# Delta-net, last pair of heads: shares of the output projection placed ahead of the inverse

## The diff under test

The ten half-shares keep their order. (0,0) goes from level 1 to ahead of the key transposes, with the waits that it needs; (1,0) goes from level 3 to between `KQ` and the first inverse step. Level 1 has none; levels 2 to 6 have (0,1), (1,1), (2,0), (2,1), (3,0); `ws` has (3,1), `u2` has (4,0), and only (4,1) stays at the chain's end.

```diff
             def chain(p):
                 q, more = p + 1, p + 1 < PAIRS
+                if not more:
+                    pe.wait_ge(s["oz_made"], PAIRS - 2)
+                    pe.wait_ge(s["wout_in"], 16)
+                    pe.wait_ge(s["logs2"], 4 * PAIRS)
+                    share(0, 0)
                 for a in range(2):
                     pe.wait_ge(s["kT_made"], 2 * p + a + 1)
...
                 fill(p, "KQ")
+                if not more:
+                    share(1, 0)
...
                     fill(p, n, (1,))
-                    if not more:
-                        i, half = divmod(n - 1, 2)
-                        if n == 1:
-                            pe.wait_ge(s["oz_made"], PAIRS - 2)
-                            pe.wait_ge(s["wout_in"], 16)
-                            pe.wait_ge(s["logs2"], 4 * PAIRS)
-                        elif n == 2:
+                    if not more and n > 1:
+                        i, half = ((0, 1), (1, 1), (2, 0), (2, 1), (3, 0))[n - 2]
+                        if n == 2:
                             pe.wait_ge(s["oz_made"], PAIRS - 1)
-                        elif n == 5:
-                            pe.wait_ge(s["part_kept"], 1)
+                        elif half == 0:
+                            pe.wait_ge(s["part_kept"], i - 1)
                         last = share(i, half)
...
                 fill(p, "ws")
                 if not more:
-                    pe.wait_ge(s["part_kept"], 2)
-                    share(3, 0)
+                    share(3, 1)
...
                 fill(p, "u2")
                 if not more:
-                    share(3, 1)
+                    pe.wait_ge(s["part_kept"], 3)
+                    share(4, 0)
...
                 else:
-                    pe.wait_ge(s["part_kept"], 3)
-                    share(4, 0)
                     share(4, 1)
```

## What the kernel has to compute

```python
def step(S, inp):
    qc, kc, vc, bc, gc = inp
    ...
    kk = jnp.einsum('bhik,bhjk->bhij', kc, kc)
    lmat = jnp.where(strict, bc[..., :, None] * kk * decay, 0.0)
    rhs = jnp.concatenate([bc[..., None] * vc, (bc * jnp.exp(G))[..., None] * kc], axis=-1)
    sol = lax.linalg.triangular_solve(lmat + eye, rhs, left_side=True, lower=True, unit_diagonal=True)
    u = sol[..., :DV] - jnp.einsum('bhck,bhkv->bhcv', sol[..., DV:], S)
    ...
o = rms_norm(o, onorm) * jax.nn.silu(z.astype(F32))
return o.reshape(B, L, GDN_VW).astype(xn.dtype) @ w_out, new_buf, s_new
```

## Where the time went without the edit

| | |
|---|---|
| time, median of 3 runs | 1546.99 us (1545.23 to 1548.07) |
| the profiled execution: time; span | 1544.02 us; 1542.2 us |
| TensorE busy | 1482.3 us (96%) |
| VectorE busy; ScalarE busy | 637.3 us (41%); 294.6 us (19%) |
| delta-net's last pair on TensorE, key transposes to the last `out_part` | 277.46 to about 356 us of the span |
| granted TensorE clock, mean | 0.991 |

### Profiler output for the unedited kernel

How to read it: one execution, slowest core, us unless ns; L and a number is a source line. 1 busy time by engine, 2 the same in 40 slices (tenths; PEclk the granted TensorE clock), 3 DMA queues, 4 the chain that set the end, 5 groups by cost and what they waited for, 6 DMA issues and landing times. The chain is left out here.

```text
span 1542.2 us, 20390 instructions
## 1 busy us (share of the span) xinstructions
PE 1482.3 (96%) x7763; PEld 746.2 (48%) x7763; DVE 637.3 (41%) x1656; ACT 294.6 (19%) x753; POOL 74.7 (5%) x123
## 2 busy tenths in 40 slices
PE   9999999899999999989989999899999999999995
PEld 8787878567333333333333435667333333333332
DVE  3666565535343332422425245644332342423324
ACT  2524242423001000000002003523101010010101
POOL 0101010100000000000000000000000000000000
PEclk9999999999999999999999999999999999999998
DMA  6432320539999999999999135794999999999993
GB/s 213 151 114 74 114 74 3 208 130 372 382 428 431 430 429 430 430 431 426 426 427 394 73 140 185 270 370 170 393 428 430 431 429 431 431 430 425 426 426 159
DMA packets 101489, 484.54 MB, mean 314 GB/s; under 512 B 16395, under 2 KB 51119, under 8 KB 67619
## 3 DMA queue, kind: packets, MB, share of 16 engines
q1 hardware_dynamic: 97090, 479.04, 76.5%
q0 software_dynamic: 4320, 4.42, 0.8%
HBM read 483.77 MB, written 10.97 MB: 321 GB/s over the span
## 5 line engine op out<-in xcount | busy, mean ns | idle before, releaser
L2460 PE MATMUL moe_ps_gate<-slots,moe_xrT 128*64 128x512 f32 x1024 | 229.5, 599 | 13.1 <-DMA slots<-in_w_gate_e_dram 13.1
L2460 PE MATMUL moe_ps_up<-slots,moe_xrT 128*64 128x512 f32 x1024 | 226.7, 595 | 0.0
L2487 PE MATMUL moe_ps_y<-slots,router_inputs 128*64 128x512 f32 x960 | 212.6, 595 | 0.0
L2333 DVE TENSOR_TENSOR resid<-resid,moe_ps_x 128x512 f32<-128x512 f32 x60 | 41.2, 687 | 258.8 <-PE moe_ps_x L2503 258.8
L2460 PEld LDWEIGHTS moe_ps_up<-slots,moe_xrT 128*64 128x64 f32 x1024 | 71.4, 137 | 150.7 <-issue 138.5
L2460 PEld LDWEIGHTS moe_ps_gate<-slots,moe_xrT 128*64 128x64 f32 x1024 | 73.1, 137 | 143.1 <-issue 142.0
L907 PE MATMUL gdn_bank<-gdn_xT,slots 128*128 128x288 f32 x512 | 136.3, 410 | 0.7 <-ACT slots L455 0.7
L2487 PEld LDWEIGHTS moe_ps_y<-slots,router_inputs 128*64 128x64 f32 x960 | 66.3, 137 | 124.9 <-issue 124.6
L2124 ACT ACTIVATE moe_xrT<-moe_ps_x,router_inputs 128x128 f32<-128x128 f32 x128 | 36.6, 368 | 379.2 <-PE moe_ps_x L2441 363.6
L907 PEld LDWEIGHTS gdn_bank<-gdn_xT,slots 128*128 128x128 f32 x512 | 92.5, 190 | 23.0 <-issue 1.8
L2302 DVE TENSOR_TENSOR router_inputs<-router_inputs,moe_ps_up 128x512 f32<-128x512 f32 x32 | 22.0, 688 | 195.2 <-PE moe_ps_up L2460 195.2
(11 more groups left out here) (508 smaller groups left out, 1847.0 us busy)
## 6 DMA issues: line engine op xcount, KB each, us to landing
slots<-in_w_gate_e_dram SPq DMA_DIRECT2D x40, 2048.0 KB, 24.7
slots<-in_w_up_e_dram SPq DMA_DIRECT2D x40, 2048.0 KB, 26.0
slots<-in_w_down_e_dram SPq DMA_DIRECT2D x40, 2048.0 KB, 27.8
slots<-in_w_gate_e_dram SPq DMA_DIRECT2D x48, 1024.0 KB, 26.5
slots<-in_w_up_e_dram SPq DMA_DIRECT2D x48, 1024.0 KB, 26.7
slots<-in_w_down_e_dram SPq DMA_DIRECT2D x48, 1024.0 KB, 26.2
slots<-in_w_in_a_dram SPq DMA_DIRECT2D x16, 1024.0 KB, 5.6
slots<-in_w_kv_dram SPq DMA_DIRECT2D x4, 2048.0 KB, 20.3
```

The costliest lines, as they stand in the source:

```text
L2333: V.tensor_tensor(half, half, banks[i][:, :], ALU.add).then_inc(s["summed"], 1)
L2460: last = T.matmul(ps[64 * e:64 * e + 64, :], xgT[:, k, 64 * e:64 * e + 64], slots[:, slot[2 * n + e], 512 * k:512 * k + 512], start=(k == ...
L2487: last = T.matmul(ps_y[64 * e:64 * e + 64, h, :], hidT[:, k, 64 * e:64 * e + 64], slots[:, slot[4 + e], 1024 * k + 512 * h:1024 * k + 512 ...
```

## Expected

TensorE was taken to set the pace in the last pair: about 3.5 us later at level 2, about 1.4 regained at the end, net about 2 us later, giving 1549.0 us (1545.8 to 1552.0).

## Timing with the edit

New time over old: 1.0055, so slower.

The changed kernel takes 1556.14 us in the median (1553.62 to 1557.45) against 1546.99 before; the ratio is 1.0055, with an interval of 1.0042 to 1.0068. It is slower by 8.5 us by the ratio and 9.2 by the medians. The profiled execution took 1556.14 us, with a span of 1554.3 against 1542.2. The profiled execution of the kernel before, at 1544.02 us, is faster than its median, so the two traces differ by 12.1 us.

The account below looks back on a forecast made before the run.

Parts of the forecast that it names:

- The wait for w_out: Front of the last pair: TensorE stands behind w_out, landing at 282.2, so the key transposes come 4.8 us later.
- The first share: Ahead of the key transposes: the moved share (0,0) adds 2.7 to 3.9 us, by the clock.
- about 3.4 us of waits ahead of level 1: Between the small steps: the later start and second share cover these waits, 1.90 for the decode inverse among them; less 3.4.
- less 3.9 for level 1's share: Level 1 of the inverse: losing its share takes 3.9 us off the sum at the front.
- the levels after it have one share each as before: Levels after level 1: one share each as before, so about 3.5 us later at level 2 stands.
- 1.4 us were to be saved: End of the pair: one decode share moves into the recurrence, so the heads' outputs come about 1.4 us sooner.
- the forecast's sum of about +2: Hand-over to the expert layer: the net is about 2 us later, and nearly all of it stays.
- the strongest way to a slower end: Front and closing products: after longer waits both run partly at the lower clock, for about 1552 us; slower had 0.34.

## Review

### Why the prediction was wrong

The forecast was 1549.0 us (1545.8 to 1552.0), within 0.2% of the kernel before; the change took 1556.14 against 1546.99. The main cause has two parts. The first share of the output projection now stands in TensorE's order ahead of the key transposes and needs w_out, whose load lands only at 282.2, while the gap that it was to fill ends at 277.5. That wait was foreseen. What followed from it was not: behind a second wait of 2.05 us, ahead of the decode block (the small triangular matrix of the sample tokens), TensorE ran levels 1 and 2 of the inverse at a granted clock of 0.50 for 13.4 us, and this is the larger part of the loss. With products that compute nothing in that second wait alone, the kernel took 1549.89 us.

The place is shown by two runs: with the first share alone moved the kernel took 1557.51 us (ratio 1.0078, 1.0062 to 1.0094); with it alone put back, and all else of the change kept, 1544.68 (0.9994, 0.9984 to 1.0004).

The account, from the traces, in us: how much longer each stretch of the last pair lasts than before, with the change, and with the change and both of TensorE's waits filled by products that compute nothing. The first and last rows are times from the start of the span, the others lengths.

| stretch on TensorE | before | change | difference | waits filled | difference |
|---|---|---|---|---|---|
| start of the key transposes | 277.46 | 286.95 | +9.49 | 284.56 | +7.10 |
| key transposes to level 1 | 10.24 | 9.62 | -0.62 | 10.27 | +0.03 |
| level 1 | 8.34 | 7.28 | -1.06 | 4.18 | -4.16 |
| level 2 | 7.33 | 9.90 | +2.57 | 7.33 | 0.00 |
| level 3 to the closing products | 44.56 | 43.62 | -0.94 | 43.61 | -0.95 |
| sum: start of the closing products | 347.93 | 357.37 | +9.44 | 349.95 | +2.02 |

The two traces differ by 12.1 us in span: 9.44 up to the closing products, 1.70 in them, and the rest in later layers that the change does not touch.

- The wait for w_out was to make the transposes 4.8 us later: right, 4.87 (282.33 less 277.46).
- The first share was put at 2.7 to 3.9 us. It pushed the transposes by 4.62, since nearly all of it ran at half clock after 7.51 us of idle.
- The first step that failed: about 3.4 us of waits ahead of level 1, the 1.90 of the decode block among them, were to be covered by the later start and by the second share, put at 2.7. The stretch did come out as forecast (0.62 less with a share of 2.68 in it), but by luck. Its waits fell only from 3.36 to 2.39, and the 1.90 became 2.05. The other 2.3 us came mostly from products that ran at a granted clock of 0.98 (286 to 296.6) where it had been 0.62 (277.46 to 282): the key products took 1.89 in place of 2.99. The wait that was counted as covered is the one behind which the clock fell.
- The second step that failed is "less 3.9 for level 1's share", together with "the levels after it have one share each as before". Without its share level 1 gave back 1.06, not 3.9, and level 2 took 2.57 more: 5.4 us off the sum. The profile before showed the lower clock too, a granted 0.57 from 288.5 to 292.5, during level 1's share itself, where that share took 3.94; the forecast read that as the price of the share and took for granted that the level without it would run at full clock.
- At the end, 1.4 us were to be saved; 0.94 were.
- With both waits filled the table gives +2.02 and the kernel 1547.54 us (ratio 1.0013, 1.0005 to 1.0022), near the forecast's sum of about +2. So the forecast had counted the order about rightly and the clock wrongly. But the kernel before had lost some of its own time to a low clock, so part of this agreement too is luck.

What the clock cost, by runs: filling only the later wait (the 2.05 us ahead of the decode block) brought levels 1 and 2 from 17.18 to 11.50 us and the kernel to 1549.89 (1.0021, 1.0012 to 1.0030), with the front left as slow as it was. Filling the front one as well brought 1547.54. By the ratios, of 8.5 us (0.0055 of 1547) 5.3 go with the half clock behind the later wait, 1.2 with that of the first share, and 2.0 are left for the order. By the medians it is 6.3, 2.4 and about 1. The first of these parts is clear of noise; the intervals of the two filled kernels overlap, so the second is shown by the trace (the first share took 4.23 us and, with the front filled, 2.84) and not by the time. Filling the front wait alone left the clock at 0.50 from 296.6 to 310 and the kernel at 1553.66 (1.0044, 1.0031 to 1.0058): the fall in levels 1 and 2 belongs to the later wait, not to the one at the front.

How the first wait brings the later one is read from the traces, and no run isolates it. VectorE begins the inverse's first step when the key products are done, 6.3 us later than before (289.67 against 283.39). GpSimd's decay of the decode states does not move with it: it starts between 288.8 and 290.1 in all eight kernels. So part of the step now falls beside it, and two VectorE operations of 0.4 us take 2.02 and 1.42. That is 2.6 us more (2.02 and 1.42 less 0.42 and 0.43), enough for the wait of 2.05. With the first share put back the same operations take 0.42 and 0.43, GpSimd comes after them, and there is no wait. With the front wait filled the steps come 2 us sooner and a later pair of operations is hit, 3.56 in place of 0.35, ahead of a wait of 2.68.

Why the clock then stayed low can be read only from a comparison. In the three kernels that ran levels 1 and 2 at 0.50, it came back only during level 2's share of 128x512 products (begun at 308.70 with the change, 307.27 with the front wait filled, 309.85 with the first share alone moved). In the kernel before, with such a share in level 1, it was back at 1.00 from 292.5. No run of the changed kernel has the wait of 2 us together with a share in level 1, so what the missing share adds is not shown by itself.

The Trainium skill, "TensorE: Matmul & The Clock Gate", section "HAM oscillation — how this bites in real kernels", tells of a kernel whose bursts of products start at the lower clock after each wait for a DMA. The first share agrees (4.78 us against 2.84 when the wait was filled).

The forecast did name the clock as the strongest way to a slower end, at 1552 us, at the front and in the closing products. The front was right. The closing products took 8.83 us in place of 7.13 in this profile, behind a wait of 2.69; but with the same wait they took 7.13 in four of the other five profiles that had it (8.52 in the fifth), so that is no steady part. The place that mattered, levels 1 and 2, it did not name.

### What to carry to other kernels

Before work is moved into a gap of an engine that runs in order, compare the landing time of each of its operands with the end of the gap, not with its start: here the operand came 4.9 us too late, and the same amount of work without that operand fitted at no cost. A wait that a profile shows must not be booked as covered before asking what else will run beside the work that ends it: here GpSimd did, and the wait grew from 1.90 to 2.05 us. When work is taken out of a stretch of small, dependent products, look at what holds the clock up there. If a wait of a few microseconds can't be avoided, products that compute nothing can be worth more than the useful work that was moved, as the 5 to 6 us here. They only won back what the new order had lost: neither kernel with the later wait filled came below the kernel before (ratios 1.0021 and 1.0013).

### What the runs showed of the hardware that was not expected

- A lower clock can last long in a stretch without idle time. From 296.6 to 310 TensorE was busy for all of 13.40 us, most of its products 128 columns wide or less, and the clock stayed at 0.50. In the kernel before, where a share of 128x512 products stood in that place, it was down for 4 us at most (0.57 granted from 288.5 to 292.5, 1.00 behind that). A filler of 1.88 us in the wait of 2.05 us ahead of the stretch kept it at 1.00 throughout.
- The gap that the change set out to fill lowers the clock as well: with 2.84 us of filler in it the key products took 1.97 us, against 3.43 in the same kernel without (granted clock from 279.9 to 283.4: 1.00 with the filler, 0.56 without).
- VectorE operations with both inputs in SBUF, 0.42 us long, took up to 2.14 us beside a GpSimd operation of 2.1 us. Which of them is hit depends on when they start, as GpSimd's own start hardly moved.
